# Delta groups of 128-token chunks: VectorE and ScalarE work in other places, and a bank of its own for part of u

## The edit

In the looped groups `sums(3, 0)` moves from place 11, ahead of `v_new`, to behind it, and the first two of the three tap steps of `taps(2)` move ahead of `v_new`; ScalarE's `begin(2)` moves ahead of the state's copy, and `ahead((2,))` behind the copy of o. In all groups VectorE's products for the far part of attn move from step k = 1 of the inverse to k = 3, those of `far(pw)` and the signal `attn_ready` from k = 1 to k = 4, and the two zeroings of attn to the start of the group. The copy `w_early` moves from VectorE to ScalarE, and its source from bank 3 to columns of bank 5 that u has left. u of the second token tile (t = 1) of the off-diagonal quadrants is written to bank 3, with its rows exchanged, and ScalarE copies u in eight pieces instead of four. The order of matmuls in `u_and_w` and `add_early` changes; their number does not.

```diff
--- before.py
+++ after.py
@@ -107,7 +107,7 @@
 HALVES_FULL = {1: (0, 0), 2: (0, 1), 5: (1, 0), 7: (1, 1), 9: (2, 0), 11: (2, 1), 13: (3, 0), 15: (3, 1)}
 HALVES_LAST = {1: (0, 0), 3: (0, 1), 6: (1, 0), 7: (1, 1)}
 SUMS_SWA = {3: (0, 1), 5: (1, 0), 7: (1, 1)}
-SUMS_FULL = {1: (0, 0), 2: (0, 1), 5: (1, 0), 6: (1, 1), 8: (2, 0), 11: (3, 0), 15: (3, 1)}
+SUMS_FULL = {1: (0, 0), 2: (0, 1), 5: (1, 0), 6: (1, 1), 8: (2, 0), 15: (3, 1)}
 SUMS_LAST = {1: (0, 0), 5: (1, 0)}
 FEW_LATER = {0: 0, 1: 1, 2: 2, 4: 3, 5: 4, 7: 5, 8: 6, 9: 7, 10: 8, 11: 9, 12: 10, 14: 11, 15: 12}
 FEW_PLACES = {0: 0, 1: 1, 2: 2, 4: 3, 6: 4, 8: 5, 9: 6, 10: 7, 11: 8, 12: 9, 13: 10, 14: 11, 15: 12}
@@ -491,14 +491,19 @@
             more(11)
             act.wait_ge(sem("uw_done"), v)
             for h in range(2):
-                r, n = half_rows(h), slice(256 * h, 256 * (h + 1))
-                ins = act.activation(u_m[r, n], ps[r, 5, n], ACT.Copy)
+                act.activation(mats(u_m)[half_rows(h), 2 * h, :], mats(ps[:, 5, :])[half_rows(h), 2 * h, :], ACT.Copy)
+                ins = act.activation(mats(u_m)[half_rows(h), 2 * h + 1, :],
+                                     mats(ps[:, 3, :])[half_rows(1 - h), 2 * h + 1, :], ACT.Copy)
             ins.then_inc(sem("u_begun"), 1)
+            act.activation(w_early, mats(ps[:, 5, :])[:, 1, :], ACT.Copy).then_inc(sem("w_begun"), 1)
             act.wait_ge(sem("uw_added"), v)
             for h in range(2):
-                r, n = half_rows(1 - h), slice(256 * h, 256 * (h + 1))
-                ins = act.activation(u_m[r, n], ps[r, 5, n], ACT.Copy)
+                act.activation(mats(u_m)[half_rows(1 - h), 2 * h, :], mats(ps[:, 5, :])[half_rows(1 - h), 2 * h, :],
+                               ACT.Copy)
+                ins = act.activation(mats(u_m)[half_rows(1 - h), 2 * h + 1, :],
+                                     mats(ps[:, 3, :])[half_rows(h), 2 * h + 1, :], ACT.Copy)
             ins.then_inc(sem("u_copied"), 1)
+            begin(2)
             more(12)
             act.wait_ge(sem("state_done"), v)
             act.activation(state, ps[:, 3, 0:256], ACT.Copy).then_inc(sem("state_ready"), 1)
@@ -506,12 +511,11 @@
                 act.preload_act_table_set("silu_and_others")
             act.wait_ge(sem("attn_ready"), v)
             ahead((0, 1))
-            begin(2)
             more(13)
-            ahead((2,))
             act.wait_ge(sem("o_done"), v)
             act.activation(e2, ps[:, 2, :], ACT.Square).then_inc(sem("o_squared"), 1)
             act.activation(o_m, ps[:, 2, :], ACT.Copy).then_inc(sem("o_copied"), 1)
+            ahead((2,))
             more(14, 15)
 
         def gate_x_dve(dve, l):
@@ -614,6 +618,8 @@
             G, GC, BETA, EG, KD = (gate_g[:, i, :] for i in range(5))
 
             dve.tensor_copy(mats(gb), over(G)).then_inc(sem("g_spread"), 1)
+            for h in range(2):
+                dve.memset(halves(attn)[half_rows(1 - h), 2 * h:2 * h + 2, h, :], 0.0)
 
             dve.wait_ge(sem("k_squared"), v)
             dve.tensor_reduce(vec[:, 1, :], mats(e2), AX.X, ALU.add)
@@ -683,13 +689,13 @@
                     for c in range(2):
                         dve.tensor_tensor(halves(attn)[half_rows(c), :, c, :], chunk(ps[:, 7, :], c), chunk(e2, c),
                                           ALU.mult)
-                if k == 1:
+                if k == 3:
                     dve.wait_ge(sem("far_decayed"), v)
                     for h in range(2):
                         r, of = half_rows(h), slice(2 * h, 2 * h + 2)
                         dve.tensor_tensor(halves(attn)[r, of, 1 - h, :], far(ps[:, 7, :])[r, of, :], far(e2)[r, of, :],
                                           ALU.mult)
-                        dve.memset(halves(attn)[half_rows(1 - h), of, h, :], 0.0)
+                if k == 4:
                     for m in range(4):
                         r = half_rows(1 - m // 2)
                         ins = dve.scalar_tensor_tensor(far(pw)[r, m, :], far(e2)[r, m, :], vec[r, 10, m:m + 1],
@@ -701,8 +707,7 @@
             taps(1)
 
             dve.wait_ge(sem("uw_done"), v)
-            dve.tensor_copy(far_inv, ps[:, 6, 0:2 * CH].rearrange("p (t n) -> p t n", t=2))
-            dve.tensor_copy(w_early, ps[:, 3, 0:P]).then_inc(sem("far_ready"), 1)
+            dve.tensor_copy(far_inv, ps[:, 6, 0:2 * CH].rearrange("p (t n) -> p t n", t=2)).then_inc(sem("far_ready"), 1)
             more(10)
             if not last:
                 sums(2, 1)
@@ -712,6 +717,8 @@
                                       ps[:, W_BANKS[c], 0:2 * CH].rearrange("p (h n) -> p h n", h=2))
             ins.then_inc(sem("w_copied"), 1)
             more(11)
+            if not last:
+                taps(2, (1, 2))
             dve.wait_ge(sem("u_copied"), v)
             dve.wait_ge(sem("ws_done"), v)
             dve.tensor_tensor(v_new.rearrange("p (h n) -> p h n", h=2), late(u_m),
@@ -721,7 +728,8 @@
                 more(12)
                 windowed()
             else:
-                taps(2)
+                taps(2, (3,))
+                sums(3, 0)
 
             dve.wait_ge(sem("o_squared"), v)
             dve.tensor_reduce(vec[:, 8, :], mats(e2), AX.X, ALU.add)
@@ -824,37 +832,42 @@
             def late_w(h, c, w, right, start):
 
                 for d in range(2):
-                    pe.matmul(ps[rows(d), W_BANKS[c], CH * h:CH * (h + 1)], w[:, CH * d:CH * (d + 1)], right,
-                              start=start, stop=True, skip_group_check=True)
+                    ins = pe.matmul(ps[rows(d), W_BANKS[c], CH * h:CH * (h + 1)], w[:, CH * d:CH * (d + 1)], right,
+                                    start=start, stop=True, skip_group_check=True)
+                return ins
 
             def u_and_w():
 
-                for m in range(4):
-                    for c in range(2):
-                        ins = pe.matmul(ps[rows(c), 5, m * P:(m + 1) * P], chunk(inv, c)[:, m, :],
-                                        vb[rows(c), m * P:(m + 1) * P], start=m == 0, stop=True, skip_group_check=True)
-                    h, t = m // 2, m % 2
-                    pe.matmul(ps[rows(h), 6, CH * t:CH * (t + 1)], far(pw)[rows(1 - h), m, :],
-                              chunk(inv, 1 - h)[:, m, :], start=t == 0, stop=True, skip_group_check=True)
+                for h in range(2):
+                    for t in range(2):
+                        for c in range(2):
+                            m, to = 2 * h + t, rows(c ^ t)
+                            pe.matmul(ps[to, 3 if t else 5, m * P:(m + 1) * P], chunk(inv, c)[:, m, :],
+                                      vb[rows(c), m * P:(m + 1) * P], start=h == 0, stop=True, skip_group_check=True)
+                for h in range(2):
+                    m = 2 * h + 1
+                    pe.matmul(ps[rows(h), 5, P:2 * P], chunk(inv, h)[:, m, :], mats(kbeg)[rows(h), m, :], start=False,
+                              stop=True, skip_group_check=True)
+                for t in range(2):
+                    for h in range(2):
+                        m = 2 * h + t
+                        pe.matmul(ps[rows(h), 6, CH * t:CH * (t + 1)], far(pw)[rows(1 - h), m, :],
+                                  chunk(inv, 1 - h)[:, m, :], start=t == 0, stop=True, skip_group_check=True)
                 for h in range(2):
                     m = 2 * h + 1
                     for c in range(2):
-                        late_w(h, c, mats(kbeg)[rows(c), m, :], chunk(inv, c)[:, m, :], h == 0)
-                for h in range(2):
-                    m = 2 * h + 1
-                    ins = pe.matmul(ps[rows(h), 3, 0:P], chunk(inv, h)[:, m, :], mats(kbeg)[rows(h), m, :], start=True,
-                                    stop=True, skip_group_check=True)
+                        ins = late_w(h, c, mats(kbeg)[rows(c), m, :], chunk(inv, c)[:, m, :], h == 0)
                 return ins
 
             def add_early():
 
-                for h in range(2):
-                    late_w(h, 1 - h, w_early[rows(h)], far_inv[rows(h), 1, :], False)
                 for t in range(2):
                     for h in range(2):
-                        m = 2 * h + t
-                        ins = pe.matmul(ps[rows(1 - h), 5, m * P:(m + 1) * P], far_inv[rows(h), t, :],
-                                        mats(u_m)[rows(h), m, :], start=False, stop=True, skip_group_check=True)
+                        m, to = 2 * h + t, rows(h ^ 1 ^ t)
+                        pe.matmul(ps[to, 3 if t else 5, m * P:(m + 1) * P], far_inv[rows(h), t, :],
+                                  mats(u_m)[rows(h), m, :], start=False, stop=True, skip_group_check=True)
+                for h in range(2):
+                    ins = late_w(h, 1 - h, w_early[rows(h)], far_inv[rows(h), 1, :], False)
                 return ins
 
             def rows(c):
@@ -937,6 +950,7 @@
             u_and_w().then_inc(sem("uw_done"), 1)
             more(fill["uw"])
             pe.wait_ge(sem("u_begun"), v)
```

(1 more changed line is left out.)

## What the kernel has to compute

```python
def gated_deltanet(p_qkv, p_z, p_b, p_a, conv_w, a_log, dt_bias, norm_w):
    qkv = jax.nn.silu(causal_dwconv(p_qkv, conv_w)).astype(f32)
    q, k, v = jnp.split(qkv, 3, axis=-1)
    ...
    o = chunk_gated_delta_rule(q, k, v, g, beta)
    o = rms_norm(o, norm_w) * jax.nn.silu(p_z.astype(f32).reshape(shp))

def chunk_gated_delta_rule(q, k, v, g, beta):
    ...
    lmat = jnp.where(strict, jnp.einsum('bnihd,bnjhd->bnhij', kb, k) * decay, 0.0)
    tinv = unit_lower_inverse(lmat)
    u = jnp.einsum('bnhij,bnjhd->bnihd', tinv, vb)
    w = jnp.einsum('bnhij,bnjhd->bnihd', tinv, kb * eg)
    a_intra = jnp.einsum('bnihd,bnjhd->bnhij', q, k) * decay
    ...
    def step(S, xs):
        v_new = u_n - jnp.einsum('bchk,bhkv->bchv', w_n, S)
        o_n = jnp.einsum('bchk,bhkv->bchv', q_n, S) + jnp.einsum('bhij,bjhv->bihv', a_n, v_new)
        S = S * c_n[:, :, None, None] + jnp.einsum('bchk,bchv->bhkv', k_n, v_new)
        return S, o_n
```

## The kernel as it stood

| | before |
|---|---|
| time, median of 3 runs (lowest to highest) | 2268.49 us (2268.47 to 2269.84) |
| time of the profiled execution | 2268.52 us |
| its span in the trace | 2266.7 us |
| TensorE matmuls busy | 2233.3 us (99%) |
| VectorE busy | 1621.5 us (72%) |
| ScalarE busy | 1109.8 us (49%) |
| GpSimd busy | 39.7 us (2%) |
| mean transfer rate | 177 GB/s |
| chain of waits that ended last | TensorE 87%, VectorE 6%, ScalarE 2%, VectorE's queue 2%, issue 1% |

### Its profile

How to read it: one execution, slowest core, us unless ns; L and a number is a source line. 1 busy time by engine, 2 the same in 40 slices (tenths; PEclk the granted TensorE clock), 3 DMA queues, 4 the chain that set the end, 5 groups by cost and what they waited for, 6 DMA issues and landing times.

```text
span 2266.7 us, 36915 instructions
## 1 busy us (share of the span) xinstructions
PE 2233.3 (99%) x13544; PEld 1907.1 (84%) x13544; DVE 1621.5 (72%) x2428; ACT 1109.8 (49%) x1570; POOL 39.7 (2%) x55
## 2 busy tenths in 40 slices
PE   9999999999999999999999999999999999999998
PEld 8887778888888888888888877788888888888887
DVE  6886775877877778545578877658777777774555
ACT  6565554644444444444465555555444444444444
POOL 0000010000000000000000000100000000000000
PEclk9999999999999999999999999999999999999999
DMA  8534446555555555555544433555555555555553
GB/s 253 172 124 129 131 140 214 161 192 190 191 190 187 185 185 204 188 200 203 193 149 149 149 112 112 166 187 186 185 186 190 192 191 191 191 211 186 185 195 139
DMA packets 295945, 401.31 MB, mean 177 GB/s; under 512 B 9384, under 2 KB 269634, under 8 KB 284098
## 3 DMA queue, kind: packets, MB, share of 16 engines
q1 hardware_dynamic: 295572, 400.22, 53.6%
q10 hardware_dynamic: 302, 0.13, 0.0%
HBM read 398.24 MB, written 2.10 MB: 177 GB/s over the span
## 4 chain that ended last, share of the span: by engine, by line
PE 87%; DVE 6%; ACT 2%; DVEq 2%; issue 1%; ACTq 0%; DMA 0%; POOL 0%; POOLq 0%
PE ps L1793 28%; PE ps L1799 14%; PE ps L1774 10%; PE ps L1776 10%; PE ps L1775 10%; PE ps L1833 8%; PE ps L1835 4%; DVE w_lo L1385 2%; DVEq L1585 1%; ACT w_hi L1153 1%; DVE scratch L554 0%; DVE h_both L1407 0%; DVE act_t L1655 0%; ACT scratch L422 0%; PE ps L880 0%
## 5 line engine op out<-in xcount | busy, mean ns | idle before, releaser
L1153 ACT ACTIVATE w_hi<-raw 128x1024 fp32r<-128x1024 f32 x740 | 781.1, 1061 | 957.7 <-PE ps L1799 522.3
L1385 DVE TENSOR_TENSOR w_lo<-raw,w_hi 128x1024 fp32r<-128x1024 f32 x744 | 899.1, 1228 | 441.6 <-ACT w_hi L1153 434.7
L1793 PE MATMUL ps<-h_both,w_hi 128*128 128x512 f32 x2816 | 885.0, 396 | 0.9 <-DVE h_both L1407 0.9
L1799 PEld LDWEIGHTS ps<-h_both,w_lo 128*128 128x128 f32 x2816 | 529.0, 188 | 125.1
L1799 PE MATMUL ps<-h_both,w_lo 128*128 128x256 f32 x2816 | 553.2, 278 | 0.0
L1793 PEld LDWEIGHTS ps<-h_both,w_hi 128*128 128x128 f32 x2816 | 428.6, 189 | 1.3 <-issue 1.3
L1833 PE MATMUL ps<-h_both,w_hi 128*128 128x512 f32 x1152 | 422.1, 407 | 0.0
L1774 PE MATMUL ps<-w_hi,h_both 128*128 128x512 f32 x960 | 376.3, 392 | 1.2 <-DVE w_lo L1385 0.6
L1776 PE MATMUL ps<-w_hi,h_both 128*128 128x512 f32 x960 | 373.7, 389 | 0.0
L1775 PE MATMUL ps<-w_lo,h_both 128*128 128x512 f32 x960 | 373.7, 389 | 0.0
L1835 PE MATMUL ps<-h_both,w_lo 128*128 128x256 f32 x1152 | 323.8, 281 | 0.0
(11 more groups left out here) (243 smaller groups left out, 1183.7 us busy)
## 6 DMA issues: line engine op xcount, KB each, us to landing
raw<-in_ffn_w_up SPq DMA_DIRECT2D x88, 2048.0 KB, 8.0
raw<-in_ffn_w_down SPq DMA_DIRECT2D x44, 2048.0 KB, 7.9
raw<-in_w_in SPq DMA_DIRECT2D x37, 2048.0 KB, 8.2
raw<-in_w_out SPq DMA_DIRECT2D x64, 512.0 KB, 6.2
x<-in_x SPq DMA_DIRECT2D x8, 256.0 KB, 6.1
raw<-in_w_in SPq DMA_DIRECT2D x4, 512.0 KB, 7.0
scratch<-in_norm_mix_post SPq DMA_DIRECT2D x2, 1024.0 KB, 9.4
scratch<-in_norm_ffn_post SPq DMA_DIRECT2D x2, 1024.0 KB, 9.9
```

The lines of the kernel that those rows point to most:

```text
L1153: act.activation(weight_part(w_hi, q, s), raw_part(l, q, s), ACT.Copy).then_inc(hi_done, 1)
L1385: dve.tensor_tensor(weight_part(w_lo, q, s), raw_part(l, q, s), weight_part(w_hi, q, s).bitcast(F32), ALU.subtract).then_inc(lo_done, 1)
L1793: pe.matmul(ps[:, up_bank(q - P_UP, i), :], w_hi[:, own(q, s), c:c + P], h_both[:, k, :, :].rearrange("p a n -> p (a n)"), start=k == 0, s ...
L1799: return pe.matmul(ps[:, up_bank(q - P_UP, i), 0:T], w_lo[:, own(q, s), c:c + P], h_hi[:, k, :], start=False, stop=True, skip_group_check= ...
```

## On the chip

Run time went down by 1.2%.

| | before | after |
|---|---|---|
| median of 4 runs each (lowest to highest) | 2268.48 us (2267.6 to 2269.84) | 2242.18 us (2241.07 to 2242.55) |
| time of the profiled execution | 2268.52 us | 2241.07 us |
| its span in the trace | 2266.7 us | 2239.3 us |
| TensorE matmuls busy | 2233.3 us | 2222.8 us |
| VectorE busy | 1621.5 us | 1617.0 us |

The ratio is 0.9883, with a 95% interval of 0.9866 to 0.99: 26.3 us faster by the medians. The two profiled executions differ by 27.4 us, because the one of after was its fastest. VectorE and ScalarE have as much to do as before; what changed is when they do it.

The account below looks back on a forecast made before the run. TensorE was taken to bound the kernel; 10.1 + 4.4 + 4.1 + 3, about 21.6 us, less some 2.5 us, gave a forecast of 2249 us, range 2243 to 2258 us.

Parts of the forecast that it names:

- the three waits named for the gain: TensorE's standstills inside the delta groups, 10.1, 4.4 and 4.1 us in total, each four times over the four looped groups.
- The wait for v_new: In the looped groups, TensorE's 10.1 us standing still for v_new would go once the fourth tile's sum stands behind it.
- The far products: Moving them out of step k = 1 of the inverse should remove TensorE's 4.4 us wait at L869.
- The transposes of o: At L893, early taps and silu behind the copy of o shorten the o_ready chain; most of 4.1 us should go.
- The half clock: After the long wait in each layer's first group, TensorE at 0.50 clock costs some 1.5 us, 3 us together; should vanish.
- The 2.5 us taken off: Deduction of some 2.5 us: attn_ready may come late in the last groups, and ScalarE's smaller copies of u cost more.
- The path by which the change could have ended slower: Late convolution, taps holding v_new, state's copy costing some 3 us more in four groups, half clock; slower: chance 0.02.
- The 2278 us: Time forecast, as about 2278 us, for the case in which the change ends slower.

## Review

### Why the prediction was right or wrong

The main cause is that v_new no longer stands behind a sum which it does not need, together with the places of the convolution's begin, taps and silu around it. In the kernel before, VectorE stood 6.33 us in each looped group in front of the sum of the fourth projection tile, waiting for ScalarE's copy of half that tile, and v_new, whose own operands were ready, waited behind it. With this sum, the begin, the taps and the silu moved, and nothing else, the kernel took 2247.09 us: 21.1 us of the measured 26.3. With the sum alone put back into the changed kernel it took 2264.86 us, 22.7 us more; with the sum alone moved in the kernel before, 2260.75 us, 7.9 us less. Which of begin, taps and silu is needed beside the sum was not tried. "TensorE: Matmul & The Clock Gate" of the Trainium skill says, under "Architectural detail", that VectorE and ScalarE take their queues strictly in order; the trace agrees: with nothing but the sum moved, v_new started at 186.68 us instead of 190.93 us in the first group.

The direction and each of the three waits named for the gain were right; the forecast of 2249 us, with 2243 us as the lower end of its range, was too high, and the 2242.18 us measured lie just below that end. The steps that failed are three terms of the sum that were mis-sized. The sum counted 21.6 us of waits and half clock and took 2.5 us off, which left 19.1 us. By the start of the same-numbered matmul in the two traces ("by positions") TensorE is 27.9 us ahead at its last matmul, 8.8 us more. Of these, 2.7 us lie at the transposes of o, 2.4 us at the matmuls of u and w, which the sum put at nothing without giving a reason, and 2.2 us in what was taken off. At the transposes the sum left out this line of the table of waits before:

```profile
PE ps L893 <- ACT scratch L514: 1.2, 2, 0.6
```

Term by term:

- The wait for v_new, forecast at 10.1 us from the table of waits, gave 11.1 us. The table counts the standing still; by positions each of the four waits cost 2.77 us, not 2.54.
- The far products, forecast at 4.4 us, gave 4.7 us, and with them moved alone the wait went and did not come back at a later step (2265.26 us in one execution). With the sum, begin, taps and silu moved as well it brought 4.0 us. This term was right.
- The transposes of o were forecast at about 4.1 us and gave 6.8 us. This is the largest miss. The 4.1 us were the waits put down to VectorE; 1.2 us more stood under ScalarE's copy of o, in front of the transposes of the next k and v right ahead, and were left out. Both come from one chain: taps, silu of v, square and copy of o, power on GpSimd, scaling. The other 1.5 us fit the difference between standing still and positions that v_new shows (an estimate: six waits at its 0.23 us each make 1.4 us). With the sum alone moved, this chain came forward less than TensorE did, and its waits grew from 5.3 to 10.1 us, which left 2260.75 us. With the taps and silu moved as well they were gone.
- The half clock, forecast at 3 us for two groups, gave 3.2 us by positions, 1.58 us each. But it is no term of its own: in the two looped groups without a half clock the transposes gained 2.4 us, in the two with it about 1.0 us. Clock and wait together make 2.4 to 2.7 us in each of the four groups. While the chain from the taps to o sets the end, a faster TensorE only waits longer, so the two terms had to be summed as one, about 10 us where 7.1 were forecast.
- The shorter matmuls of u and w were not counted at all: 2.4 us over the looped groups by positions. Alone on the kernel before, this part brought nothing (2268.24 us in one execution), because 2.0 us of it came back at the transposes, whose waits grew from 5.3 to 7.2 us; taken out of the changed kernel it cost 0.9 to 1.8 us. In these matmuls the two outputs that fall on the same partitions now go to two banks. The same page of the Trainium skill, under "Why this matters for your kernels", tells to write packed small matmuls to as many banks as there are row tiles; the stretch of 1.47 us that became 1.06 us agrees, though here the order of the matmuls changed with the bank, and no run parts the two.
- The 2.5 us taken off for a late attn_ready in the last groups and smaller copies on ScalarE were too much: outside the looped groups the lead shrank by 0.3 us in all. The last groups lost 0.7 us in both layers together, in waits for the low part of the weights and not for attn_ready, and no wait of TensorE stands behind ScalarE's copies of u.

The path by which the change could have ended slower, taps that hold v_new back and a late copy of the state, did not come: the convolution was begun at 181.24 us in the first group, the taps ran in idle time, and TensorE came to v_new's matmuls 1.6 us after v_new was done. The 2278 us named for it do not follow from its terms: four times 3 us on 2268.5 us are 2280.5 us, without any half clock.

### What to carry to other kernels

Where an engine runs its list in order, ask of each instruction on the critical chain what stands ahead of it and is not needed by it; a wait of 6 us in front of a sum that nobody needed yet cost 2.8 us of TensorE in each group. Moving that one instruction alone brought 7.9 us of 26.3, because the work displaced behind the chain became the next thing waited for; fill the idle time with it at once. A shorter piece of TensorE's work ahead of waits that other engines set brought nothing while they stood (2268.24 us) and 0.9 to 1.8 us once they were gone, so such parts are to be priced with the waits taken out, not one by one.

### What the runs showed of the hardware

The clock did not fall after every wait of the same length: in the kernel before, TensorE waited 2.5 us for v_new in all four looped groups, and the granted clock fell to 0.50 (1.2 GHz) behind it in the first of each layer alone. With the far products alone moved the four waits were 2.54 us again, and the clock fell to 0.50 behind those of layer 0's first and layer 1's second group, so it does not hang on the group alone. With waits of 3.8 to 3.9 us, in the run with the sum put back, a stretch below the full clock followed all four. A shorter wait is not safe either: with u and w alone changed, the clock stayed at 1.00 behind the 2.54 us for v_new in layer 0's first group and fell to 0.50 behind waits of 0.61 and 1.68 us at the transposes, where the second ended 7.5 us later. With the sum moved alone, where no wait in the delta groups was over 1.7 us, it fell in none of them in the traced execution. Why some of these waits are followed by it and others not was not tried.

The cost of such a stretch was 1.58 us by TensorE's positions, but 0.2 to 0.3 us net in the kernel before (2.5 to 2.7 us for clock and transposes together in the groups that had one, 2.4 us in those that had none), because TensorE waited that much less at the transposes behind it. The times of the executions fit: the one of the kernel before at a granted clock of 0.999 took 2268.45 us and those at 0.996 took 2268.18 to 2270.28 us, while with the sum moved alone 0.999 went with 2258.64 and 2259.55 us and 0.997 with 2262.1 and 2262.35 us.
